# A decoder layer's opening: x tiles three in flight, the first weight chunk asked for at once, odd tiles scaled on ScalarE, the first products by 256 tokens

### What is the reference?

```python
x = x + 0.5 * swiglu(rmsnorm(x, ffn1_norm), ffn1_w_gate, ffn1_w_up, ffn1_w_down)   # here
proj = rmsnorm(x, mix_norm) @ w_in                 # then one projection,
x = x + merged(attention(proj), short_conv(proj)) @ w_out   # attention and a gated convolution,
x = x + 0.5 * swiglu(rmsnorm(x, ffn2_norm), ffn2_w_gate, ffn2_w_up, ffn2_w_down)   # second FFN

def swiglu(h, w_gate, w_up, w_down):               # w_gate, w_up: 1024 x 2816
    return (jax.nn.silu(h @ w_gate) * (h @ w_up)) @ w_down
```

### What was edited?

Tiles 0 to 7 of `first` are loaded with at most three in flight (before, tiles 0 to 3 went out together and each later one waited for the tile three before it). Chunk 0 waits for no tile, chunk c (1 to 6) for tile 2c-1 instead of 2c, at most tile 7. The scaling of odd tiles is done by ScalarE. The products of chunks 0 and 1 of the first block are made in two halves of 256 tokens, each with two tiles of `hT` as its dependency; gate and up halves alternate. The constants' load comes a little sooner in the queue, and the scheduler's model counts transfers in the first 60 us at 315 instead of 250 bytes per ns.

```diff
+XIF = 3
+NSPLIT = 2
@@ pass_
-                dma_free = max(dma_free, t + o.cost + 1.3) + o.byt / 250e3
+                dma_free = max(dma_free, t + o.cost + 1.3) + o.byt / (315e3 if t < 60.0 else 250e3)
@@ constants
-    dma("sp", "set0", ..., writes=[d_par0], key=50.1)
+    dma("sp", "set0", ..., writes=[d_par0], key=49.9)
@@ first(t)
-                           after=[xls[t - 3]] if t >= 4 else []))
+                           after=[xls[t - XIF]] if t >= XIF else []))
...
-            op("dve", lambda e: e.tensor_scalar(out=xn[i][:], in0=src[:], scalar1=rr_, scalar2=None, op0=ALU.mult),
-               c_dve(1024, 1.2), [d_src, d_rr[n]], [d_xn[i]])
+            if t % 2:
+                op("act", lambda e: e.activation(out=xn[i][:], in_=src[:], func=AF.Copy, scale=rr_), c_act(1024, 1), [d_src, d_rr[n]], [d_xn[i]])
+            else:
+                op("dve", lambda e: e.tensor_scalar(out=xn[i][:], in0=src[:], scalar1=rr_, scalar2=None, op0=ALU.mult),
+                   c_dve(1024, 1.2), [d_src, d_rr[n]], [d_xn[i]])
@@ chunk c of ffn
-  wload(..., after=[] if s or c >= NGU else [prog[2 * c]] if f else [xls[min(7, 2 * c)]])
+  wload(..., after=[] if s or c >= NGU else [prog[2 * c]] if f else [xls[min(7, 2 * c - 1)]] if c else [])
@@ products
-                    for a, b in ((0, bg), (1, bu)):
-                        op("pe", [lambda e, k=k, a=a, b=b, i=i, sl=sl: e.matmul(
-                            bank(b), lhsT=gu[i][:, a, k, :], rhs=hT[sl][:, k, :], start=(k == 0), stop=(k == 7)) for k in range(8)],
-                           c_mm(*[512] * 8), [d_gu[i], d_hT[sl]], b.deps)
+                    two = f == 0 and s == 0 and c < NSPLIT
+                    for h2, n2, a, b in ((0, 256, 0, bg), (0, 256, 1, bu), (256, 256, 0, bg), (256, 256, 1, bu)) if two else ((0, 512, 0, bg), (0, 512, 1, bu)):
+                        op("pe", [lambda e, k=k, a=a, b=b, i=i, sl=sl, h2=h2, n2=n2: e.matmul(
+                            bank(b)[:, h2:h2 + n2], lhsT=gu[i][:, a, k, :], rhs=hT[sl][:, k, h2:h2 + n2], start=(k == 0 and h2 == 0),
+                            stop=(k == 7), skip_group_check=n2 < 512) for k in range(8)],
+                           c_mm(*[n2] * 8), [d_gu[i], d_hT[sl][h2 // 128:(h2 + n2) // 128]], b.deps)
```

More of the change, by code:

```diff
@@ L927, in norm @@
            c_dve(1024), [d_src, d_rr[i], d_gain], [d_dst], key=key)
-    dma("sp", "set0", lambda e: e.dma_start(out=par0[:], in_=par_d[:, P_TRI:NPAR]), 135168, writes=[d_par0], key=50.1)
+    dma("sp", "set0", lambda e: e.dma_start(out=par0[:], in_=par_d[:, P_TRI:NPAR]), 135168, writes=[d_par0], key=49.9)
     op("pool", lambda e: e.memset(mh[:], -0.5), 0.2, writes=[d_mh], key=-100)
@@ L1050, in ffn @@
                 if s < 2:
-                    wload("pool", f"gu{f}{i}", f"{f}gu{c}", flat, [d_gu[i]], after=[] if s or c >= NGU else [prog[2 * c]] if f else [xls[min(7, 2 * c)]])
+                    wload("pool", f"gu{f}{i}", f"{f}gu{c}", flat, [d_gu[i]], after=[] if s or c >= NGU else [prog[2 * c]] if f else [xls[min(7, 2 * c - 1)]] if c else [])
                 else:
```

### What does the profiler show before the change?

One profiled execution on the slowest core, in us unless ns is written; L12 is line 12 of the kernel. 1 busy time (PEld: TensorE's weight loads), 2 busy tenths in 40 slices (PEclk: granted clock), 3 DMA queues, 4 the chain that ended last, 5 costly groups with the idle time before them and its releaser, 6 DMA issues.

```text
span 3021.4 us, 47199 instructions; the slowest of 8 cores (3011.8 to 3021.4 us)
## 1 busy us (share of the span) xinstructions
PE 2987.0 (99%) x16000; PEld 1415.6 (47%) x16000; DVE 982.6 (33%) x1477; ACT 1011.2 (33%) x1798; POOL 749.0 (25%) x1415
## 2 busy tenths in 40 slices
PE   7999999999999999999999999999999999999999
PEld 3444444444444454545444445454444444444444
DVE  4223133223234544443554626242211121211111
ACT  2112112112124566768536476772210110110110
POOL 2101011111044654443645636221100000000000
PEclk9999999999999999999999999999999999999999
DMA  9967867998728786856796959587783674232212
GB/s 180 162 163 174 178 181 159 166 189 208 152 66 192 152 187 160 182 155 158 171 210 151 224 134 203 145 185 206 130 149 112 147 181 118 77 105 98 77 50 91
DMA packets 365400, 462.95 MB, mean 153 GB/s; under 512 B 218096, under 2 KB 227568, under 8 KB 363760
## 3 DMA queue, kind: packets, MB, share of 16 engines
q1 hardware_dynamic: 327152, 315.94, 41.6%
q0 software_dynamic: 31680, 120.93, 22.5%
q10 hardware_dynamic: 6336, 23.07, 1.9%
HBM read 394.63 MB, written 107.81 MB: 166 GB/s over the span
## 4 chain that ended last, share of the span: by engine, by line
PE 97%; DMA 1%; issue 0%; ACT 0%; SPq 0%; DVE 0%; POOL 0%; ACTq 0%; DVEq 0%; POOLq 0%
PE pb L1066 40%; PE pb L1315 23%; PE pb L1093 20%; PE pb L1277 4%; PE pb L1384 3%; PE pb L1173 2%; PE pb L1290 2%; PE pb L1212 1%; PE pb L1216 1%; DMA rng<-w 0%; DMA h<-hq 0%; DMA xr<-x 0%; ACT pt L1281 0%; PE pb L1013 0%; POOL mg L1362 0%
## 5 line engine op out<-in xcount | busy, mean ns | idle before, releaser
L1066 PE MATMUL pb<-hT,gu 128*128 128x512 bf16 x5632 | 1220.1, 380 | 1.6 <-DVE hT L1015 1.6
L1066 PEld LDWEIGHTS pb<-hT,gu 128*128 128x128 bf16 x5632 | 551.5, 98 | 667.4 <-issue 5.3
L1070 ACT ACTIVATE sg<-pb 128x512 f32<-128x512 f32 x352 | 210.1, 597 | 1206.4 <-PE pb L1066 1201.6
L1093 PE MATMUL pb<-wd,actT 128*128 128x512 bf16 x2816 | 610.2, 379 | 0.0
L1315 PE MATMUL pb<-hM,rng 128*128 128x512 bf16 x2560 | 601.0, 379 | 2.5 <-DMA rng<-w 1.2
L1072 DVE TENSOR_TENSOR actT<-sg,pb 128x512 bf16<-128x512 f32 x352 | 242.1, 688 | 933.5 <-PE pb L1066 927.6
L1281 ACT ACTIVATE pt<-pb,negM,rK 128x512 bf16<-128x512 f32 (+3 forms) x640 | 421.9, 712 | 67.0 <-PE pb L1277 52.4
L1093 PEld LDWEIGHTS pb<-wd,actT 128*128 128x128 bf16 x2816 | 275.6, 98 | 331.4
L1315 PEld LDWEIGHTS pb<-hM,rng 128*128 128x128 bf16 x2560 | 246.6, 98 | 274.3 <-issue 4.5
L1053 POOL DMA_DIRECT2D gu<-w x88 | 47.2, 536 | 662.7 <-PE pb L1066 574.0
L1097 DVE SCALAR_TENSOR_TENSOR xr<-pb,xr 128x512 f32<-128x512 f32 x128 | 88.4, 691 | 374.2 <-PE pb L1093 369.4
(11 more groups left out here) (111 smaller groups left out, 1801.3 us busy)
## 6 DMA issues: line engine op xcount, KB each, us to landing
rng<-w SPq DMA_DIRECT2D x448, 256.0 KB, 4.3
gu<-ws POOLq DMA_DIRECT2D x88, 512.0 KB, 8.0
gu<-w POOLq DMA_DIRECT2D x88, 512.0 KB, 4.6
xr<-x SPq DMA_DIRECT2D x67, 512.0 KB, 5.6
w<-gu ACTq DMA_DIRECT2D x44, 512.0 KB, 5.4
w<-ws POOLq DMA_DIRECT2D x32, 522.0 KB, 22.6
x<-xr SPq DMA_DIRECT2D x32, 512.0 KB, 5.7
xm<-x SPq DMA_DIRECT2D x64, 256.0 KB, 6.1
```

The lines of the kernel that those rows point to most:

```text
L1066: op("pe", [lambda e, k=k, a=a, b=b, i=i, sl=sl: e.matmul(bank(b), lhsT=gu[i][:, a, k, :], rhs=hT[sl][:, k, :], start=(k == 0), stop=(k == ...
L1070: op("act", lambda e, q=q, bg=bg: e.activation(out=sg[q][:], in_=bank(bg), func=AF.Silu), c_act(512), bg.deps, [d_sg[q]])
L1093: op("pe", [lambda e, k=k, b=b, hf=hf, j=j, u=u: e.matmul(bank(b), lhsT=actT[:, j, k, u * 128:(u + 1) * 128], rhs=wd[:, k, hf * 512:(hf + ...
```

### What were the times without the change?

| | us |
|---|---|
| time, median of 3 (lowest, highest) | 3018.95 (3017.91, 3022.24) |
| profiled execution: its time | 3022.92 |
| its span on the slowest core (core 0) | 3021.4 |
| spans of the eight cores | 3011.8 to 3021.4 |
| TensorE busy with matmuls | 2987.0 (99%) |
| ScalarE, VectorE, GpSimd busy | 1011.2, 982.6, 749.0 |
| TensorE busy in 0 to 10, 10 to 20, 20 to 30 us | 1.01, 3.04, 9.90 |
| share of the DMA engines' time in the same stretches | 0.77, 1.04, 1.01 |

### What was expected?

TensorE bounds the kernel, transfers its opening, where alone the change could act: first product 4.8 us sooner, perhaps 0.5 us saved by scaling, 1 us off for TensorE running dry, about 4 us in sum: 3015 us, range 3010 to 3020.

### Did it help?

Run time stayed within half a per cent, up by 0.18%.

| | before | after |
|---|---|---|
| time, median of all runs (us) | 3021.09 (22 runs) | 3027.38 (22 runs) |
| ratio of the times, 95% interval | | 1.0018 [1.0011, 1.0024] |
| profiled execution: its time, its slowest core's span (us) | 3022.92, 3021.4 | 3027.27, 3025.7 |
| span, mean of the eight cores (us) | 3015.6 | 3021.0 |
| tile 1 squared, mean of the cores (us) | 8.82 | 12.51 |

The medians hold some executions in which one die had a lower granted clock, and the profiled execution of the last experiment is another (there only the undisturbed cores 4 to 7 are read); the ratios leave such executions out, the mean spans in the table of the experiments such dies. The ratio says 0.18% more, about 5.4 us. Idle time here counts the gaps of 0.15 us and more.

The account below looks back on a forecast made before the run.

Parts of the forecast that it names:

- tile 1 by about 9.5: Opening transfers: three tiles and one chunk cost 8.9 us, so from 2 us all are in by about 11.
- The first half-width product: Opening on TensorE: with the same 5.8 us behind the transfers, it starts near 15.3, 4.8 us sooner.
- TensorE may run dry; I take off 1 us: Near 25 to 33 us: eight tiles and three or four chunks need 25 to 29 us of transfer; 1 us lost.
- Scaling odd tiles on ScalarE saves perhaps 0.5 us: Opening, scaling of odd tiles: moving it to ScalarE saves perhaps 0.5 us of queueing.
- The strongest way to the other side: Opening: chunk 0 delays tiles 0 to 3, gaps break early products, later order adds a few us: 3025 us; slower 0.05.

Follow-up runs that it names:

- the last experiment: The changed kernel with chunk 0 asked for behind tile 0 again and all tiles scaled on VectorE again; ratio to the kernel before 1.0005 [0.9990, 1.0019].

### Why was the prediction wrong?

The time was forecast to fall by 4 us, to 3015; it rose by 0.18%, about 5.4 us, to 3027.4, out of the range of 3010 to 3020. (2 us of the distance to the forecast are the kernel before itself: 3021.1 over 22 runs, 3018.95 over the three that the forecast started from.) The main cause is the request of chunk 0 at once. Put into the old kernel alone, with every queue in its old order, it moved the square of tile 1 from 8.8 to 12.4 us, the first product from 19.0 to 22.0, and the end of the first block's gate and up products (the start of its first down product) by 2.2 us. Taken out of the changed kernel, with the queues ordered anew, it gave back 2.8 of the 5.3 us that the change costs at that point, and 2.5 of the 4.1 us by which the mean span of the cores grew over all runs.

- **What bounds it.** That TensorE bounds the kernel, that only the opening can win or lose, and that the opening hangs on transfers, held: from the first down product to the end it took 2840 us in both kernels, and the loss in front of it was 5.3 us.
- **The step that failed** is "tile 1 by about 9.5". The prediction added up the cost of three tiles and one chunk, 8.9 us, had all in by about 11, and put tile 1 only 0.5 us later than before, without asking how chunk and tiles share the engines. Both were in flight together: chunk 0 landed at 11.8 instead of 15.8, and tile 1 was squared at 12.5 us. A tile has a long chain behind it (square, root, scale, transposes, copy: 5.8 us from the square of tile 3 to the first product before), a chunk has none. The chunk came 4.0 us sooner to wait for tiles that were squared 3.7 and 3.5 us later (tile 1 at 12.5 instead of 8.8, tile 3 at 16.7 instead of 13.1, means of the cores).
- **The shares.** Between 6 and 10 us, with both queues at work, the changed kernel moved 728 packets of chunks and 768 of tiles (all cores), and the chunks' took 68% of the engines' time, the tiles' 35%; in the kernel before the tiles had that stretch almost to themselves. It could have been worked out ahead. From the shares and packets of the two queues before (59.1% of 16 engines for 40 us over 915 packets; 35.9% over 1296), a chunk's packet takes 0.41 us of an engine, a tile's 0.18 us. The Trainium skill ("DMA: Bandwidth & Descriptors", section "Queues, rings and completion order") says that a DMA engine goes round the queues that have work, a packet from each. An estimate by that page gives the chunks' queue 0.41 of every 0.59 us, some 70%, while both have work. The trace agrees, with its 68% and about as many packets from either queue. Tile 1 was put back by 3.6 to 3.7 us, about the 3.7 us of engine time that one chunk takes.
- **"The first half-width product** (256 tokens) **starts near 15.3, 4.8 us sooner".** It started at 21.3, 2.35 us later than the full-width one had. Of the 6.0 us between forecast and trace, 3.0 are the late tile 1, and 3.0 the way from its square to the product: 8.8 us instead of the 5.8 assumed. There the scheduler had put the transposes of all four tiles ahead of the product in TensorE's queue, so halves that need two tiles waited for four. The order followed the scheduler's model, which lets the transfers come one after another. With the scheduler told when tiles and chunks had landed in the changed kernel's trace, it put products ahead of tile 3, they started at 19.0, and 2.2 us came back.
- **"TensorE may run dry; I take off 1 us".** Right in kind, too small: 2.45 us more idle time, and 0.6 us (mean of the cores) for matmuls at the lower clock behind the gaps. With the request of chunk 0 alone put back behind tile 0 the products did start early, at 17.0, and TensorE then idled 3.9 us: starting sooner on the same supply moves the idle time behind the start.
- **"Scaling odd tiles on ScalarE saves perhaps 0.5 us".** No run showed a saving; TensorE waited up to 1.35 us at a time for those scalings in the changed kernel. Their price is not settled: beside the request of chunk 0, undoing them gave 1.1 us at the first down product (four cores of one execution) and 0.9 us in the mean spans, with a standard error of 0.6. Asking for chunks 1 to 6 one tile sooner cost about 1.3 us at that point, and 1.4, with the same error, in the mean spans: with all chunk requests put back, the scaling kept, the mean span was that of the kernel before. In both runs the queues' order changed as well, so these two sizes stay open.
- **The strongest way to the other side** was that chunk 0 takes transfer time from the tiles, tile 1 comes no sooner than tile 3 had, with gaps behind, at 3025 us. Tile 1 was squared at 12.5 us, tile 3 had been at 13.1: it is what happened, and a kernel slower by over 0.2% was given one chance in twenty. That the ratio stayed within 0.2%, the outcome given 0.74, is luck: it fits the loss of 0.18% as it would have fitted the gain of 0.13% that was forecast.

### What carries over to other kernels?

When transfers keep the DMA engines busy, asking for something sooner makes something else later: for each transfer compare the length of the chain behind it, and ask later for what is used directly, though not so late that it holds up the first product itself, as the chunk did at 17.0 us when it was asked for behind tile 0 again. An earlier start on the same supply is worth only what the supply can follow up, so add up when the last tile comes, not when the first product starts. In a fixed queue a smaller dependency (half the tokens) gains nothing unless the instruction also stands ahead of the work that it no longer needs, and that follows from the scheduler's model, so compare its landing times with a trace first.

### What did the runs show of the hardware?

- Two DMA queues with work at once moved about as many packets each (728 and 768 between 6 and 10 us), so the queue with the longer packets (0.41 against 0.18 us of an engine) had two thirds of the engines' time (68% against 35%).
- GpSimd's queue stood 5.0 us before a request that waited for a tile, with the ready root of an older tile behind it. Putting this root, and three others like it, ahead of the requests gave back 0.3 us: the longest wait in the trace was not the one that counted.
- The first matmuls of the opening ran at about half the later pace in every kernel (in the kernel before the first full-width ones start 0.427 us apart, later ones 0.216; 16 took 6.20 us, later 3.62) while the records give a granted clock of 1.00 for that stretch, so the pace, not the record, shows it. After a stretch of 4 us with 1.27 us of TensorE work the records do show a slow one, 0.72 over the next 6 us, with 32 half-width matmuls in 5.32 instead of 3.66 us.
